# A decoder trunk on eight cores: attention's opening reordered, and the last combine with two norm buffers

## The chip, the cores and the metric

The kernel runs on one Trainium2 chip, on all eight of its cores. Each core takes one quarter of one of the two sequences; the cores don't talk to each other. The metric is the device time of the slowest core, in microseconds (us). Besides TensorE (matmuls), VectorE, ScalarE and GpSimd, each core has SyncE, which only issues transfers here. Transfers issued by GpSimd go through one queue (q0), those of SyncE through another (q1); both use the core's 16 DMA engines.

## The reference, cut to what matters

```python
h = concat([meta, x])                                   # (2, 16 + 8192, 1024) float32
h = h + short_conv_mixer(rms_norm(h, g0), w_in, conv_w, w_out)
h = h + hierarchical_moe(rms_norm(h, g1), ...)          # 32 experts, top 2 of one group
k, v = split(rms_norm(h, kv_norm_g) @ w_kv)             # rotary on k, 4 heads of 64
h = h + sliding_window_attention(rms_norm(h, attn_norm_g), w_q, w_o, sinks, k, v)
h = h + hierarchical_moe(rms_norm(h, g4), ...)
out = rms_norm(h, final_norm_g)[:, 16:]                 # meta tokens dropped

# attention: 128-token window; the sink joins the softmax's sum but carries no value
p = softmax(concat([s, sink]))[..., :-1]
# moe: out = sum over the two chosen experts of weight * (silu(t @ wg) * (t @ wu)) @ wd
```

## The kernel before

**Tiles and stages.** A core holds its 2178 tokens (2048 of its own, 130 of the piece before) in SBUF as `h`, features on the 128 partitions in 8 chunks, tokens along the free dimension. Work goes by tiles of 256 tokens (the first is shorter, 128 or 130) and blocks of 128. There are five stages with a barrier behind each of the first four: convolution and routing (0 to about 420 us), experts of layer 0 (to 791), attention with K and V and the routing of layer 1 (to about 1318), experts of layer 1 (to 1656), and the last combine with the final norm. The program is written per engine: each stage has a function for each of them, in which an instruction waits for semaphores and then runs, in the order written. Inside a stage an order of steps k is common to all engines, and each piece of a tile's work has a fixed step; a tile follows the one before by 8 steps in the convolution and attention, by 2 in the last combine.

**Rows of the experts.** The expert stages write their results into `ys` in DRAM. The combine fetches, for each block, the first and the second expert's rows with two indirect gathers issued by GpSimd (`gather_y`, L159; buffers `y1`, `y2`), scales the first on ScalarE (`ZMIX_act`, L1495), adds the second with its weight on VectorE (L1610), transposes the sum on TensorE in two halves (`ZADD_pe`, L1421, bank 6) and adds it to `h` on VectorE (L1604).

**Attention's opening.** The K and V weights (`wk`, `wv`, L968 and L969) are fetched at the end of the first expert stage, behind the last row scatter and ahead of the barrier, whose memset is L288. Behind the barrier GpSimd issues gathers 0 and 1, cos and sin of two tiles, the mask, and the Q and O weights (L1283, L1285), all in one queue, and then goes into its steps; gather 2 comes at step 3. VectorE first makes two tables `tab` from the mask (L1583), ScalarE overwrites their row 0 with the exponentials of the sinks (L1507), and only then does either begin step 0. Blocks 0, 1, 2, 3, 4 are combined from steps 0, 8, 10, 16, 18. Tile `ti` is squared at step 8 ti + 5 (L294), summed at + 6 (L298), its reciprocal root is made at + 7 (`RS_act`, L303 and L305). GpSimd multiplies it in (`XH_pool`, L1265), ScalarE makes `xk` from that (L1501) and GpSimd `xq` (`XQ_pool`, L1273). K is projected at + 10, V at + 11, the four parts of Q at + 12 to + 15 (L1360, L1371). All of these projections share bank 4; the V copies of ScalarE (L1486 to L1491, step + 11) free it for the first part of Q. Tile 0 has no Q. From step 12 on GpSimd also copies 54 pieces of expert weights to DRAM as bf16 (`copy_w`, L578), one in 1.44 steps.

**The last combine** gathers six blocks ahead, has the same chain for each block (L1683, L1718, L1704, L1726), and then per tile: square (L294), sum (L298), Ln and Exp into the one buffer `rstd` (L303, L305), and the product with gain and `rstd` into `ob`. VectorE makes `NV` = 5 of the 8 chunks, one instruction each (L1658); GpSimd makes the other 3 with one product over all three (L1672) and one scaling each (L1676). Then SyncE writes 1 MB (L1740), from two buffers in turn. ScalarE must wait for both engines' chunks of the tile before it may overwrite `rstd`.

**The convolution's start.** `conv_sp` fetches small constants, among them the router's weights and bias `wr` (L639) and `rb` (L640); `conv_pool` fetches `w_in` in eight parts of 768 KB (L654) and the tokens of the tiles. A step is one part of one tile (L682); ScalarE copies the gates out (L732, L734) and makes the first tap (L737), VectorE multiplies (L808) and adds the other taps (L792).

## Time and profile before

| what | value |
|---|---|
| runs of the kernel before | 1780.65, 1757.41, 1788.09 us (median 1780.65) |
| profiled execution, its own time | 1759.29 us |
| its span on the slowest core (core 3) | 1757.5 us |
| spans of the eight cores | 1726.7 to 1757.5 us |
| busy share on core 3: TensorE, VectorE, ScalarE, GpSimd | 72%, 48%, 42%, 42% |
| chain that ended last: TensorE, DMA, VectorE, issue, GpSimd, ScalarE | 38%, 23%, 15%, 11%, 8%, 4% |

The span is the time from the first to the last instruction of one core; the time of an execution is a little longer. A busy share is a mean over stages with different limits. The chain is read back from the last instruction: what released it, what released that, and so on.

### The profile page before, as it was taken

Reading aid. Unit: us, or ns where it says so; the run is one execution under the profiler, and the core shown is the slowest. Engines: PE = TensorE matmul, PEld = TensorE weight load, DVE = VectorE, ACT = ScalarE, POOL = GpSimd, SP = SyncE. Lnnn points to the kernel's source line nnn. Section 1 sums busy time; section 2 is a strip of 40 time slices with the busy share of each in tenths; the row PEclk is TensorE's granted clock in tenths of the full one; section 3 lists DMA queues with packets and bytes.
Section 4 is the critical chain, followed back from the end, with each engine's and each line's share of the span. In section 5 each row is a group of like instructions: output and inputs, shape, how many; then the busy total and the mean of one; then the engine's idle time right before and its main releaser. Section 6 shows DMA issues by size and latency. Waiting matters only on the chain.

```text
span 1757.5 us, 34125 instructions; the slowest of 8 cores (1726.7 to 1757.5 us)
## 1 busy us (share of the span) xinstructions
PE 1257.3 (72%) x11490; PEld 964.0 (55%) x11490; DVE 848.1 (48%) x1947; ACT 746.4 (42%) x1197; POOL 738.6 (42%) x920
## 2 busy tenths in 40 slices
PE   2898899963576976872568786778726877888553
PEld 2787788853464765651335564554524655666442
DVE  2567576655222222221357778777652322322277
ACT  2454354431232432332367766666412333333253
POOL 2011423234232433314687667664242333333387
PEclk8999899976798998985778888888857999999855
DMA  9998987982799898979877544445446899999695
GB/s 167 241 149 189 163 125 125 174 144 84 165 244 228 212 255 191 223 202 200 168 137 142 112 121 99 88 85 98 106 181 146 222 248 248 248 265 254 207 316 189
DMA packets 108973, 314.60 MB, mean 179 GB/s; under 512 B 36803, under 2 KB 47427, under 8 KB 98388
## 3 DMA queue, kind: packets, MB, share of 16 engines
q0 software_dynamic: 58800, 178.10, 56.0%
q1 hardware_dynamic: 50004, 134.33, 22.4%
q8 instruction: 96, 1.57, 0.4%
q14 instruction: 73, 0.60, 0.1%
HBM read 566.13 MB, written 163.58 MB: 415 GB/s over the span
## 4 chain that ended last, share of the span: by engine, by line
PE 38%; DMA 23%; DVE 15%; issue 11%; POOL 8%; ACT 4%; DVEq 1%; POOLq 0%; ACTq 0%; SPq 0%
DMA sb_arena<-wcat,sb_o_rw 11%; PE psb L1016 9%; PE psb L682 7%; DMA sb_wov<-wcat,sb_o_rw 6%; PE psb L1040 5%; PE psb L386 4%; PE psb L1360 3%; DMA ys<-sb_yh 3%; PE psb L694 2%; PE psb L979 2%; DMA sb_arena<-w_in 2%; POOL sb_xq L1273 2%; POOL sb_y L159 1%; PE psb L1411 1%; PE psb L298 1%
## 5 line engine op out<-in xcount | busy, mean ns | idle before, releaser
L1125 DVE TENSOR_TENSOR sb_hd<-psb,sb_sil 128x256 bf16<-128x256 f32 (+1 forms) x128 | 58.6, 458 | 481.0 <-PE psb L1016 448.4
L682 PE MATMUL psb<-sb_xnA,sb_arena 128*128 128x256 bf16 (+1 forms) x1728 | 204.3, 281 | 22.5 <-DVE sb_xnA L781 12.1
L682 PEld LDWEIGHTS psb<-sb_xnA,sb_arena 128*128 128x128 bf16 x1728 | 170.1, 104 | 46.6 <-issue 23.8
L1040 PE MATMUL psb<-sb_arena,sb_hd 128*128 128x512 bf16 (+1 forms) x640 | 166.5, 391 | 0.6 <-ACT sb_yo L1087 0.3
L1016 PEld LDWEIGHTS psb<-sb_xT,sb_arena 128*128 128x128 bf16 x2048 | 144.0, 99 | 25.9 <-issue 25.2
L1016 PE MATMUL psb<-sb_xT,sb_arena 128*128 128x160 bf16 x2048 | 156.1, 236 | 0.7 <-ACT sb_sil L1073 0.7
L1083 ACT ACTIVATE sb_yh<-psb 32x1024 f32<-32x1024 f32 x64 | 64.8, 1013 | 184.2 <-PE psb L1040 171.7
L159 POOL DMA_INDIRECT sb_xo<-xs,sb_o_rx x64 | 65.8, 1028 | 183.3 <-PE psb L979 140.9
L1016 PE MATMUL psb<-sb_xU,sb_arena 128*128 128x128 bf16 x1024 | 71.7, 235 | 76.6 <-DMA sb_arena<-wcat,sb_o_rw 76.6
L1073 ACT ACTIVATE sb_sil<-psb 128x256 f32<-128x256 f32 (+1 forms) x128 | 52.6, 411 | 168.3 <-PE psb L1016 163.5
L1016 PE MATMUL psb<-sb_xU,sb_wov 128*128 128x128 bf16 x1024 | 73.3, 238 | 70.5 <-DMA sb_wov<-wcat,sb_o_rw 70.2
L1064 ACT ACTIVATE sb_xT<-psb 128x1024 bf16<-128x1024 bf16 x64 | 65.5, 1024 | 123.7 <-PE psb L979 121.0
L1016 PEld LDWEIGHTS psb<-sb_xU,sb_arena 128*128 128x128 bf16 x1024 | 66.8, 107 | 90.4 <-issue 89.4
L1016 PEld LDWEIGHTS psb<-sb_xU,sb_wov 128*128 128x128 bf16 x1024 | 68.5, 108 | 83.9 <-issue 82.4
L163 POOL DMA_INDIRECT xs<-sb_xr,sb_slot x66 | 71.0, 1076 | 86.1 <-DVE sb_slot L484 41.4
L578 POOL DMA_DIRECT2D wb<-wcat x99 | 53.3, 545 | 98.3 <-PE psb L682 98.0
L1040 PEld LDWEIGHTS psb<-sb_arena,sb_hd 128*128 128x128 bf16 (+1 forms) x640 | 54.8, 100 | 71.0 <-issue 35.2
L159 POOL DMA_INDIRECT sb_y<-ys,sb_slot x66 | 71.8, 1088 | 40.3 <-PE psb L1421 20.9
L159 POOL DMA_INDIRECT sb_wov<-wcat,sb_o_rw x32 | 32.3, 1010 | 132.9 <-PE psb L1040 112.1
L1360 PE MATMUL psb<-sb_xq,sb_arena 128*128 128x256 bf16 x512 | 70.0, 297 | 23.6 <-POOL sb_xq L1273 12.5
L163 POOL DMA_INDIRECT ys<-sb_yo,sb_o_rx x64 | 64.4, 1007 | 53.4 <-ACT sb_yo L1087 37.9
L1134 DVE COPY sb_ym<-psb 128x1024 f32<-128x1024 f32 x64 | 78.1, 1221 | 17.0 <-PE psb L1040 16.5
(209 smaller groups left out, 2877.6 us busy)
## 6 DMA issues: line engine op xcount, KB each, us to landing
wb<-wcat POOLq DMA_DIRECT2D x99, 512.0 KB, 11.2
sb_arena<-wb SPq DMA_DIRECT2D x33, 1024.0 KB
ys<-sb_ym SPq DMA_DIRECT2D x64, 512.0 KB
sb_arena<-wcat POOLq DMA_DIRECT2D x31, 1024.0 KB
sb_arena<-wb SPq DMA_DIRECT2D x33, 512.0 KB
sb_xg<-xs SPq DMA_DIRECT2D x64, 256.0 KB
sb_arena<-wcat POOLq DMA_DIRECT2D x31, 512.0 KB
xs<-sb_zrow SPq DMA_DIRECT2D x1, 10240.0 KB, 119.0
```

The source lines that it names most:

```text
L159: return nc.gpsimd.indirect_dma_start(out=out, out_offset=None, in_=src, in_offset=bass.IndirectOffsetOnAxis(ap=idx, axis=0), bounds_check ...
L163: return nc.gpsimd.indirect_dma_start(out=dst, out_offset=bass.IndirectOffsetOnAxis(ap=idx, axis=0), in_=src, in_offset=None, bounds_check ...
L386: mm = nc.tensor.matmul(ps[:, 3584 + 64 * b:3584 + 64 * b + 36], lhsT=B["x32"][:, c, 128 * b:128 * b + 128], rhs=B["wr"][:, c, :], start=( ...
L578: nc.gpsimd.dma_start(out=dst, in_=src).then_inc(S("cp%d%d" % (l, i % 4)), 16)
L682: mm = nc.tensor.matmul(ph(bank, half, n), lhsT=wcol(j, c, part), rhs=xn[ti % 2][:, c, :n], start=(c == 0), stop=(c == NCH - 1))
L1016: mm = nc.tensor.matmul(ps[:, bank * 512 + f * n:bank * 512 + (f + 1) * n], lhsT=w_[:, col:col + 128], rhs=x_[:, c, 0:n], start=(c == 0), ...
L1040: mm = nc.tensor.matmul(ps[0:b - a, (bank + half) * 512:(bank + half + 1) * 512], lhsT=hd[G % 2][:, f, a:b], rhs=w_[:, col:col + 512], sta ...
L1064: nc.scalar.activation(out=xT[gm(l, i) % 5][:, :, 0:128], in_=ps[:, (n % 2) * 512:(n % 2) * 512 + 512].bitcast(BF16).rearrange("p (c x) -> ...
L1083: nc.scalar.activation(out=yh[g % 2][:], in_=ps[0:T2, 3072:4096], func=AF.Copy).then_inc(S("y67"), 1)
L1125: nc.vector.tensor_tensor(out=hd[G % 2][:, :, 0:n], in0=ps[:, 1536:1536 + 2 * n].rearrange("p (f x) -> p f x", f=2), in1=sil[G % 2][:, :, ...
L1134: nc.vector.tensor_copy(out=ym[g % 2][:], in_=ps[:, 2048:3072]).then_inc(S("ymc"), 1)
L1360: mm = nc.tensor.matmul(ph(4, half, n), lhsT=w3[:, c, col + half * 128:col + half * 128 + 128], rhs=x_[:, c, :n], start=(c == 0), stop=(c ...
```

## The change

1. The mask, the validity table `kvalid`, the scales `esc` and the two tables `tab` now live outside the attention stage. The mask is fetched in the convolution ahead of `w_in`'s third part; the other three transfers and the sinks' two rows are issued by SyncE behind `rb`. At the convolution's step 4 VectorE makes the tables and ScalarE the exponentials, from two rows that lie in buffers not yet in use there.
2. K and V weights are fetched behind the barrier, after gathers 0 and 1 and cos and sin. Gather 2 goes ahead of the Q weights, gather 3 between Q and O weights.
3. Block 1 is combined at step 5 instead of 8; blocks 1 and 2 are transposed into bank 7 and don't wait for a norm.
4. ScalarE's stage begins with an Ln of one column.
5. For tiles 0 and 1, VectorE does what `XH_pool` and `XQ_pool` did.
6. The weight copies of layer 1 begin at step 18 instead of 12.
7. Last combine: `NV` = 7, `rstd` has two buffers, and Ln waits for the chunks of the tile before the last.

```diff
@@ es: kept for the whole program
+        kvalid, esc, mask, tab = ...
@@ conv_sp
+                    nc.sync.dma_start(out=kvalid[:], in_=kbias_d.rearrange("p (v b) -> p v b", v=3)).then_inc(S("tab2"), 16)
+                    nc.sync.dma_start(out=esc[:], in_=esc_d[:]).then_inc(S("tab2"), 16)
+                    for i in range(2):
+                        nc.sync.dma_start(out=es32[i], in_=sinkrow_d[i:i + 1, :]).then_inc(S("tab2"), 16)
@@ conv_pool, for j in range(8)
+                        if j == 2:
+                            nc.gpsimd.dma_start(out=mask[:], in_=mask_d[:]).then_inc(S("tab"), 16)
@@ conv_act
+                        if k == 4:
+                            act.wait_ge(S("tab2"), 64)
+                            act.wait_ge(S("tabs"), 2)
+                            for i in range(2):
+                                nc.scalar.activation(out=tab[i][0:1, :], in_=es32[i], func=AF.Exp).then_inc(S("sinks"), 1)
@@ conv_dve
+                            if k == 4:
+                                dve.wait_ge(S("tab"), 16)
+                                for i in range(2):
+                                    nc.vector.tensor_copy(out=tab[i][:]..., in_=mask[:, 0:128]...).then_inc(S("tabs"), 1)
@@ moe_pool
-                    if l == 0:
-                        pool.wait_ge(S("down"), max(unit_m[(0, 29)], unit_o[(0, NOV[0] - 1)]) + 1)
-                        nc.gpsimd.dma_start(out=flat[:, 16384:18432], in_=wk_d[:]).then_inc(S("wk"), 16)
-                        nc.gpsimd.dma_start(out=flat[:, 18432:20480], in_=wv_d[:]).then_inc(S("wv"), 16)
@@ phase_stream
+                def z_step(b):
+                    ti = 0 if b == 0 else (b + 1) // 2
+                    return 5 if b == 1 else 8 * ti + 2 * (b - blk_of(0, ti))
+                def z_bank(b):
+                    return 7 if b in (1, 2) else 6
@@ stream_pool
                     load_cs(1)
-                    nc.gpsimd.dma_start(out=mask[:], in_=mask_d[:]).then_inc(S("tab"), 16)
+                    nc.gpsimd.dma_start(... wk_d[:]) ; nc.gpsimd.dma_start(... wv_d[:])
+                    gather_y(2)
                     ... wq, two parts
+                    gather_y(3)
                     ... wo, two parts
-                                if k == 8 * ti + 2 * (b - blk_of(0, ti)) + 3:
+                                if b > 1 and k == 8 * ti + 2 * (b - blk_of(0, ti)) + 3:
                                     gather_y(b + 2)
-                        for ti, hf in part_at(k, 7, 2, 0):
-                            XH_pool(ti, hf)
-                        for ti, hf in part_at(k, 9, 2):
-                            XQ_pool(ti, hf)
+                        for ti, hf in part_at(k, 7, 2, 2):
+                            XH(pool, ti, hf)
+                        for ti, hf in part_at(k, 9, 2, 2):
+                            XQ(pool, ti, hf)
-                            if k == 12 + 13 * x // 9:
+                            if k == 18 + 13 * x // 9:
                                 copy_w(1, x)
@@ stream_act
-                    act.wait_ge(S("tab2"), 64)
-                    act.wait_ge(S("tabs"), 2)
-                    for i in range(2): ... AF.Exp of the sinks
-                    act.wait_ge(S("sinks"), 2)
+                    nc.scalar.activation(out=rstd[:, 0:1], in_=epsb[:, 0:1], func=AF.Ln).then_inc(S("warm"), 1)
+                    act.wait_ge(S("warm"), 1)
@@ stream_dve
-                    ... the two tables
+                        for ti, hf in part_at(k, 7, 2, 0):
+                            if ti < 2:
+                                XH(dve, ti, hf)
+                        for ti, hf in part_at(k, 9, 2):
+                            if ti < 2:
+                                XQ(dve, ti, hf)
@@ phase_final
-                NV = 5
+                NV = 7
-                rstd = sb(st, "rstdF", [128, TW], F32)
+                rstd = [sb(st, "rstdF%d" % i, [128, TW], F32) for i in range(2)]
-                            act.wait_ge(S("fout"), NV * ti)
-                            act.wait_ge(S("foutp"), (NCH - NV) * ti)
-                            RS_act("F", ti, rstd, 6, TW)
+                            act.wait_ge(S("fout"), NV * (ti - 1))
+                            act.wait_ge(S("foutp"), (NCH - NV) * (ti - 1))
+                            RS_act("F", ti, rstd[ti % 2], 6, TW)
```

## Rows read from the trace of the kernel before

**Rows 1.** The slowest of the cores: span, mean granted clock.

```profile
core 3: 1757.5 us, clock 0.847
```

**Rows 2.** Chain of waits, attention's opening: start us, us, what.

```profile
785.26 5.86 DMA ys<-sb_yh
...
792.23 1.06 POOL sb_y L159
...
799.22 7.62 DMA sb_mask<-mask
...
809.06 2.01 ACT sb_tab L1507 x2
...
819.18 14.32 DMA sb_y<-ys,sb_slot
```

**Rows 3.** Timeline of the last combine: start us, us, engine, line, [idle before, releaser].

```profile
1690.30 2.11 POOL L159 DMA_INDIRECT sb_y<-ys,sb_slot  x1 [0.27 <-issue]
...
1708.84 0.47 ACT L303 ACTIVATE sb_rstdF<-psb,sb_epsb 128x256 f32<-128x256 f32 x1 [5.97 <-POOL sb_ob L1676]
...
1710.00 2.08 DVE L1658 SCALAR_TENSOR_TENSOR sb_ob<-sb_h,sb_gains_sb,sb_rstdF 128x256 f32<-128x256 f32 x5 [2.70 <-ACT sb_rstdF L305]
...
1714.15 1.74 POOL L1672 TENSOR_TENSOR sb_ob<-sb_h,sb_rstdF 128x768 f32<-128x768 f32 x1
...
1716.06 3.52 POOL L1676 TENSOR_SCALAR sb_ob<-sb_ob,sb_gains_sb 128x256 f32<-128x256 f32 x3 [0.17 <-POOL sb_ob L1672]
...
1719.73 0.47 ACT L303 ACTIVATE sb_rstdF<-psb,sb_epsb 128x256 f32<-128x256 f32 x1 [6.03 <-POOL sb_ob L1676]
...
1741.54 3.99 DVE L1658 SCALAR_TENSOR_TENSOR sb_ob<-sb_h,sb_gains_sb,sb_rstdF 128x256 f32<-128x256 f32 x5 [1.18 <-ACT sb_rstdF L305]
```

**Rows 4.** DMA issues of the convolution's start: KB each, us to landing.

```profile
sb_wr<-wr SPq DMA_DIRECT2D x1, 144.0 KB, 15.7
...
sb_rb<-rb SPq DMA_DIRECT2D x1, 18.0 KB, 28.5
```

**Rows 5.** Chain of waits, from the second experts' end.

```profile
1653.92 2.40 DMA ys<-sb_yh
...
1657.43 1.03 POOL sb_y L159
...
1658.74 5.44 DMA sb_y<-ys,sb_slot
```

**Rows 6.** DMA issues of attention's opening: number, KB each, median us to landing.

```profile
sb_arena<-wq POOLq DMA_DIRECT2D x2, 1024.0 KB, 16.9
sb_arena<-wo POOLq DMA_DIRECT2D x2, 1024.0 KB, 27.2
```

**Rows 7.** DMA queues of the last combine: packets, MB, share of 16 engines.

```profile
q0 software_dynamic: 4623, 16.78, 47.2%
q1 hardware_dynamic: 8387, 8.57, 26.3%
```

**Rows 8.** Timeline of attention's opening.

```profile
832.27 1.15 ACT L1495 ACTIVATE sb_y<-sb_y,sb_slotw 128x1024 f32<-128x1024 f32 x1 [6.20 <-DMA sb_y<-ys,sb_slot]
...
833.59 1.28 DVE L1610 SCALAR_TENSOR_TENSOR sb_y<-sb_y,sb_slotw 128x1024 f32<-128x1024 f32 x1 [3.85 <-DMA sb_y<-ys,sb_slot]
...
844.51 5.27 POOL L1265 TENSOR_TENSOR sb_arena<-sb_h,sb_rstdK 128x1024 f32<-128x1024 f32 x2 [2.10 <-ACT sb_rstdK L305]
...
851.83 3.57 PE L1360 MATMUL psb<-sb_xk,sb_arena 128*128 128x256 bf16 x16 [2.85 <-ACT sb_xk L1501]
...
859.15 0.47 ACT L1486 ACTIVATE sb_Vc<-psb,sb_kvalid 128x256 bf16<-128x256 f32 x1 [6.53 <-PE psb L1371]
...
862.72 3.33 PE L1360 MATMUL psb<-sb_xq,sb_arena 128*128 128x256 bf16 x16 [2.85 <-POOL sb_xq L1273]
```

**Rows 9.** Timeline of the convolution's start.

```profile
48.03 0.42 DVE L808 TENSOR_TENSOR sb_u<-psb,sb_gcs 128x256 f32<-128x256 f32 x1 [4.63 <-PE psb L682]
...
49.02 0.19 ACT L744 ACTIVATE sb_u<-sb_u 128x2 f32<-128x2 f32 x1
```

More of the change, by code:

```diff
@@ L128, in S @@
             if name not in made:
-                fresh = name.rstrip("0123456789") in SOFT or not spare
-                if name.startswith(("fy", "wx")):
-                    made[name] = loaded.pop()
-                else:
-                    made[name] = es.enter_context(nc.semaphore(name)) if fresh else spare.pop()
+                pool_of = loaded if name.rstrip("0123456789") in SOFT else spare
+                made[name] = pool_of.pop() if pool_of else es.enter_context(nc.semaphore(name))
             return made[name]
@@ L194, in build_program @@
         o_rw = [sb(es, "o_rw%d" % i, [128, NOV[i]], I32) for i in range(2)]
+        kvalid = sb(es, "kvalid", [128, 3, NKB], F32)
+        esc = sb(es, "esc", [128, 2], F32)
+        mask = sb(es, "mask", [128, 256], BF16)
+        tab = [sb(es, "tab%d" % i, [128, 1024], BF16) for i in range(2)]
         def cc(k):
@@ L338, in dispatch_act @@
                 if l == 0:
+                    act.wait_ge(S("sinks"), 2)
                     act.wait_ge(S("ssR"), D_)
@@ L629, in phase_conv @@
                 B = dispatch_buffers(st, 0, sb(st, "xn32", [128, NCH, TW], F32)[:, :, :])
+                es32 = [x_[0:1, :, :].rearrange("p c x -> p (c x)").bitcast(F32) for x_ in (B["sq"], B["xnb"])]
                 NS = 8 * NT0
@@ L804, in conv_dve @@
                             n = CONV_TILES[ti][1]
+                            if k == 4:
+                                dve.wait_ge(S("tab"), 16)
+                                for i in range(2):
+                                    nc.vector.tensor_copy(out=tab[i][:].rearrange("p (i x) -> p i x", i=8),
+                                                          in_=mask[:, 0:128].unsqueeze(1).to_broadcast([128, 8, 128])).then_inc(S("tabs"), 1)
                             dve.wait_ge(S("jval"), s + 1)
@@ L851, in phase_conv @@
                 retire(("ssA", "lnA", "rsA"), NT0)
-                retire_loads(["x%d" % ti for ti in range(NT0)], 16)
+                retire_loads(["x%d" % ti for ti in range(NT0)] + ["win%d" % j for j in range(8)], 16)
         def phase_moe(l):
@@ L1173, in phase_stream @@
                 cs = [sb(st, "cs%d" % i, [128, 2, TW], BF16) for i in range(2)]
-                kvalid = sb(st, "kvalid", [128, 3, NKB], F32)
-                esc = sb(st, "esc", [128, 2], F32)
-                mask = sb(st, "mask", [128, 256], BF16)
-                tab = [sb(st, "tab%d" % i, [128, 1024], BF16) for i in range(2)]
                 KA = sb(st, "KA", [128, R * 128], BF16)
@@ L1189, in phase_stream @@
                 PT = [sb(st, "PT%d" % i, [128, 1024], BF16) for i in range(3)]
-                es32 = [x_[0:1, :, :].rearrange("p c x -> p (c x)").bitcast(F32) for x_ in (xk, xq)]
                 rden = [sb(st, "rden%d" % i, [64, 512], F32) for i in range(2)]
@@ L1308, in stream_pool @@
                         for x in range(3 * len(COPIED[1])):
-                            if k == 12 + 13 * x // 9:
+                            if k == 18 + 13 * x // 9:
                                 copy_w(1, x)
                 def stream_sp():
-                    nc.sync.dma_start(out=kvalid[:], in_=kbias_d.rearrange("p (v b) -> p v b", v=3)).then_inc(S("tab2"), 16)
-                    nc.sync.dma_start(out=esc[:], in_=esc_d[:]).then_inc(S("tab2"), 16)
-                    for i in range(2):
-                        nc.sync.dma_start(out=es32[i], in_=sinkrow_d[i:i + 1, :]).then_inc(S("tab2"), 16)
                     nc.sync.dma_start(out=B["wr"][:], in_=wr_d[1].rearrange("(c p) f -> p c f", p=128)).then_inc(S("rw1"), 16)
@@ L1420, in ZADD_pe @@
                         c = hf * 4 + c4
-                        mm = nc.tensor.transpose(out=psum[6][:, c4 * 128:(c4 + 1) * 128], in_=y1[b % 2][:, c * 128:(c + 1) * 128], identity=ident[:])
+                        mm = nc.tensor.transpose(out=psum[z_bank(b)][:, c4 * 128:(c4 + 1) * 128], in_=y1[b % 2][:, c * 128:(c + 1) * 128], identity=ident[:])
                     mm.then_inc(S("zt"), 1)
@@ L1503, in stream_act @@
                 def stream_act():
-                    act.wait_ge(S("tab2"), 64)
-                    act.wait_ge(S("tabs"), 2)
-                    for i in range(2):
-                        nc.scalar.activation(out=tab[i][0:1, :], in_=es32[i], func=AF.Exp).then_inc(S("sinks"), 1)
-                    act.wait_ge(S("sinks"), 2)
+                    nc.scalar.activation(out=rstd[:, 0:1], in_=epsb[:, 0:1], func=AF.Ln).then_inc(S("warm"), 1)
+                    act.wait_ge(S("warm"), 1)
                     for k in range(STEPS):
@@ L1580, in stream_dve @@
                 def stream_dve():
-                    dve.wait_ge(S("tab"), 16)
-                    for i in range(2):
-                        nc.vector.tensor_copy(out=tab[i][:].rearrange("p (i x) -> p i x", i=8),
-                                              in_=mask[:, 0:128].unsqueeze(1).to_broadcast([128, 8, 128])).then_inc(S("tabs"), 1)
                     for k in range(STEPS):
@@ L1604, in stream_dve @@
                                         nc.vector.tensor_tensor(
-                                            out=h[:, hf * 4:hf * 4 + 4, tb:tb + 128], in0=psum[6][:, :].rearrange("p (c x) -> p c x", c=4),
+                                            out=h[:, hf * 4:hf * 4 + 4, tb:tb + 128], in0=psum[z_bank(b)][:, :].rearrange("p (c x) -> p c x", c=4),
                                             in1=h[:, hf * 4:hf * 4 + 4, tb:tb + 128], op=ALU.add).then_inc(S("zadd"), 1)
```

39 lines of the change are left out of this document (21 added, 18 removed).

## The prediction, made before the changed kernel was run

> **What bounds the kernel now.** I took the slowest core first [rows 1]: its span is 1757.5 us, 1.8 us less than that execution's own time of 1759.29 us. That time agrees with the lowest run shown (1757.41) and lies 21 us under the median (1780.65); the sum below is made against 1759.3. The chain of waits then says where the edited stages stand on the path. At the opening of attention it runs through a transfer of the mask, the sinks' exponentials and then one gather of 14.32 us; TensorE has nothing of the next stage to do until the first block is combined [rows 2]. The reader is to see that no engine is full there: tables, gathers and weights stand in one queue, in the order in which GpSimd wrote them. The second place is the last combine. Its timeline shows ScalarE standing 6 us before a norm, released by GpSimd, tile after tile [rows 3]. The third is the convolution's start, where small transfers wait long in full DMA engines [rows 4]. Both expert stages are untouched, and their time is carried over.
>
> **The barrier before attention.** It waits for the last rows of the expert output. In the first layer they took 5.86 us, with the K and V weights (two transfers of 512 KB) issued ahead of them; the same step of the second layer, with nothing ahead, took 2.40 us [rows 2, 5]. Moving the weights behind the barrier gives 3.4 us, so the first gather goes out at 792.2 - 3.4 = 788.8. The bounds are 0 and 3.5.
>
> **The tables.** Mask, sinks and their exponentials leave the path: 7.62 us from the mask's issue to its landing, and two ScalarE passes of 1.0 us that end at 811.1 [rows 2]. The first combine no longer starts then but when its rows land. The last combine shows a pair of gathers landing 6.8 us after the first issue, with a free queue (1657.4 to 1664.2) [rows 5]: 795.6 here. The load of ScalarE's table for Exp and Ln stays, but the one-column Ln brings it under that wait. So block 0 is combined some 15 us earlier. What is next late is not compute but the queue, and this decides.
>
> **The queue up to tile 1.** Tile 1 needs blocks 1 and 2, but ScalarE takes block 4's first scaling at step 18, ahead of the V copies of step 19 that free the bank for the first Q projection. I therefore price the landing of block 4. Before, everything from the first gather to the landing of block 2 took 833.5 - 792.2 = 41.3 us of a queue that was full all the time [rows 2]: gathers 0, 1 and 2, cos and sin, mask, 4 MB of Q and O weights. New in front of block 4 are K and V weights and the gathers 3 and 4. Two 1024 KB weights land at 16.9 us in the median and the next two at 27.2, so one costs 5.2 us [rows 6], and K and V together cost the same. All 32 gathers of the last combine kept the engines busy for 47.2% of 102 us, 1.5 us each [rows 7], so a block costs 3.0 and two cost 6.0. The mask was 128 small packets, at most 0.8 us. Block 4 lands at 788.8 + 41.3 + 5.2 + 6.0 - 0.8 = 840.5. Behind it stand the scaling (1.15) and the V copies of two blocks (eight of 0.5 us, overlapping, about 3 us): the first Q projection starts at about 845.5 instead of 862.7 [rows 8]. That is a gain of 17 us, the 3.4 of the barrier among it.
> The other side: were the queue no bound, the engines would set it. VectorE makes tile 1's normalized tile with two passes of at most 1.28 us each (the row with 128x1024 and two tensors in SBUF) where GpSimd took 5.27, and the second block's add no longer waits behind GpSimd's norm [rows 8]. Counting block 0 at 795.6, blocks 1 and 2 with their transposes to 820, square, sum and norm 5, XH and XK 5.6, K projection 3.6 and V 6.8, Q starts at 840.5: a gain of 22. At the low end each gather again takes 14.32 us behind weights that are now issued between them, and 9 are left. What tile 1 gains stays: each later tile follows the one before by order of steps, and the DMA engines have room behind 1000 us. The 54 weight copies, begun 6 steps later, end at step 94 of 109, before the attention's last tiles, so I cost them at nothing; if they ran into the last row scatters, it would be some 10 us, twice one weight's 5.2.
>
> **The last combine.** A tile has its end on three engines. Before, GpSimd paced it: four gathers 1.31 us apart (1657.43 to 1658.74) [rows 5], one pass of 1.74 and three of 1.17 make 10.5, and the norms stand 10.9 us apart (1708.84 to 1719.73) [rows 3]. After, GpSimd has one chunk, about 1.9 us. VectorE has two blocks of 1.28 + 1.28 and seven chunks. A chunk took 0.41 us alone (2.08 for five) and 0.80 (3.99) beside GpSimd's passes [rows 3]; I take 0.41, since GpSimd now hardly computes. That is 8.0 us a tile. The DMA engines need (47.2% + 26.3%) of 102 us over eight tiles: 9.4 us [rows 7]. So the pace is 9.4 instead of 10.9 on three intervals: 4.4 us. The tail's last two intervals (6.4 us) were norm, 1.74 and 3.12 us of GpSimd in series; with two buffers square, sum and norm (1.9 + 1.9 + 1.0) set 4.8: 3.2 us. The last tile ends with 2.9 us of VectorE instead of 4.9 of GpSimd: 2.0 us. In all 9 us. The bounds are 0 (a queue or VectorE in place of GpSimd) and 16 (the DMA sum of 75 us from 1659, and then one last tile).
> Here a lock could speak against the edit. One GpSimd gather took 2.11 us against 1.03 while VectorE ran a combine [rows 3]. If each of the 20 gathers after the first 12 were held so, it would be 22 us on GpSimd, which by then has 16 us to spare: 6 us of the 9 lost. The Trainium skill's "SBUF — State Buffer", section "SBUF: two separate sides", says the two engines hold one port pair exclusively, a VectorE op with two SBUF inputs only against a GpSimd op that reads SBUF; by that rule the chunks run alone once GpSimd's passes are gone, and the sum stays 9.
>
> **The convolution.** It takes on one mask transfer ahead of the third weight (128 packets, at most 0.8 us of the queue that its start waits for), four small transfers on SyncE, two VectorE copies (in a pause of 4.6 us) and two ScalarE passes of 1.0 us behind step 4's work at 49.0 [rows 9]. TensorE runs two steps ahead of ScalarE's copies, so most of these 2.0 us don't reach it: +1 us with the mask's share, between 0 and 2.8. These transfers must be there at 49. The router's bias, 128 small packets, took 28.5 us, 13 us more than the larger one ahead of it [rows 4]. Two further transfers of this kind end between 36 (at the larger one's pace, 1024 packets in 15.7 us) and 58.5. I take 45 and no stall; the bounds of a stall are 0 and +36 us, with all four at 13.3 us each.
> The Trainium skill's "DMA: Bandwidth & Descriptors", section "Queues, rings and completion order", has an engine alternate between queues at packet boundaries. By it the tables would each wait for a few weight packets and be in time; the 13 us of the bias leave that open.
>
> **Sum.** 1759.3 - 17 - 9 + 1 = 1734 us.
>
> **The rivals.** (B) Both ends better: the queue isn't the bound (22), the last combine reaches 16 and the table costs nothing, 1721. For it: the full queue of the opening held small packets that moved slowly. Against: one gather waited 14.32 us behind weights [rows 2]. (C) Attention's gain is taken back: gathers 3 and 4 behind weights, 9 us in place of 17, or 8 are lost in the later tiles; 1742. (D) The last combine stays where it is, because DMA and VectorE are as near as 9.4 and 8.0 to the 10.9: 1743. (E) Slower: the small tables on SyncE's queue land late, and ScalarE, in order, stands at step 4 with the copies of gates behind it; TensorE stops two steps later. With 13.3 us for each of the four behind the bias (31.9 us) they land at 85, a stall of 36 us in place of the 1: 1734 - 1 + 36 = 1769. It ends slower than before from a landing at 49 + 26 = 75. For it: the bias; against: two of the four are single rows. (F) The edit doesn't do what it says, because the combine of block 0 still waits for something other, as the row gather at 14.32: 1755.
>
> **How the numbers follow.** The forecast has 0.45, B 0.18, C 0.14, D 0.12, E 0.07, F 0.04. The forecast's own range is 1724 to 1746. The stated range, 1712 to 1765, takes in B, C, D and F, and the 21 us that the median before lies above its profiled execution, in part. Only about two per cent can be told from no change in this kernel; that line is at 1724 from the profiled time. B and the lower edge of the forecast are beyond it: with the scatter of runs 0.32 faster, 0.63 within, 0.05 slower.
>
> **What would show it.** The last rows before the barrier take under 3 us; no mask is in the chain after it; block 0's scaling starts some 8 us after the barrier; block 4's gathers land near 840 and the first Q projection starts 53 to 58 us after the barrier's end instead of 71; its lead is still there at the first router of attention and at the second expert stage. In the last combine norms stand 9 to 9.5 us apart, chunks take 0.41, and from barrier to end it is 92 us instead of 101. In the convolution ScalarE's Exp passes start at 49, and TensorE has no gap there. The prediction is wrong if the lead at the first Q projection is under 9 or is gone later, if VectorE's chunks still take 0.8, or if TensorE stops at step 7 of the convolution.

## The result and the profile after

The changed kernel took 1745.8 us in the median of 20 runs, the kernel before 1764.3 us in 20 runs beside it: a ratio of 0.9896, with a 95% interval of 0.9869 to 0.9922. It is 18.3 us, or 1.0%, faster: the interval excludes no change, but the gain lies inside the two per cent that the prediction had named as its line. The profiled execution took 1740.5 us against the 1759.3 us from which the sum started; the forecast was 1734, with a range of 1712 to 1765.

The table divides the span at GpSimd's first instruction behind each barrier (L288 or L289) and gives the mean of the eight cores in us. The expert stages scatter by some 5 us even where their code is the same (e2 and e4: 379.9 and 374.8), so a single pair of them shows nothing smaller.

```
kernel                     ratio to before, interval   conv  experts0+barrier  attention  experts1  last combine
before                     1                          411.7  374.9             520.9      336.9     100.4
after                      0.9896 [0.9869, 0.9922]    413.7  372.7             507.2      337.4      95.2
e1 combine alone           0.9976 [0.9946, 1.0005]    414.1  378.1             521.7      341.9      96.5
e2 opening alone           0.9931 [0.9891, 0.9971]    414.8  379.9             509.9      342.1     101.6
e3 gather 4 first          0.9876 [0.9836, 0.9916]    416.6  378.0             502.0      343.4      95.3
e4 three outputs           0.9876 [0.9829, 0.9923]    415.4  374.8             508.1      342.1      90.5
e5 share alone             0.9984 [0.9946, 1.0022]    414.4  380.8             520.6      342.8      96.3
e6 norm buffers alone      0.9969 [0.9931, 1.0008]    413.8  379.8             519.4      340.2      95.6
e7 K, V weights ahead      0.9926 [0.9880, 0.9972]    414.9  380.8             513.5      341.7      97.2
e8 norms on GpSimd         0.9926 [0.9886, 0.9965]    415.8  379.5             512.6      342.0      96.9
e9 tables at the opening   0.9963 [0.9916, 1.0011]    415.6  378.3             516.8      339.5      93.4
e10 block 1 late           0.9857 [0.9777, 0.9938]    415.3  376.6             508.1      340.9      95.6
e11 gathers first          0.9816 [0.9772, 0.9860]    416.0  376.3             500.1      342.1      90.8
e12 5 chunks, 3 outputs    0.9908 [0.9870, 0.9946]    416.4  377.3             508.5      343.1      95.2
```

**The barrier and attention's opening.** The chain of waits of core 3, the core of [rows 2], through the same stretch (start, us, what):

```profile
784.16 2.42 DMA ys<-sb_yh
...
789.00 6.73 DMA sb_y<-ys,sb_slot
...
819.23 25.30 DMA sb_y<-ys,sb_slot
```

The last rows take 2.42 us where they took 5.86 (in the mean of the cores 2.4 and 5.0), the mask is gone, and what ends last is now one gather of 25.3 us: block 4's, issued behind the Q and O weights. The timeline of the same core:

```profile
786.81 0.10 POOL L289 MEMSET sb_epsb<- 128x1 f32 x1 [3.33 <-DMA ys<-sb_yh]
...
786.99 1.28 ACT L1521 ACT_TABLE_LOAD   x1 [2.90 <-POOL sb_epsb L289]
...
794.24 1.15 ACT L1512 ACTIVATE sb_y<-sb_y,sb_slotw 128x1024 f32<-128x1024 f32 x1 [5.75 <-DMA sb_y<-ys,sb_slot]
...
842.08 1.15 ACT L1512 ACTIVATE sb_y<-sb_y,sb_slotw 128x1024 f32<-128x1024 f32 x1 [10.93 <-DMA sb_y<-ys,sb_slot]
...
847.21 3.42 PE L1376 MATMUL psb<-sb_xq,sb_arena 128*128 128x256 bf16 x16
```

The table load now lies under the first gather, block 0 is scaled 7.4 us behind the barrier, block 4 waits 10.9 us for its rows, and 5 us later Q starts. In the mean of the cores Q's first projection starts 57.9 us behind the barrier where it was 71.8. The lead of 13.9 us is 15.4 at tile 8's K projection and 13.7 at the stage's end.

**The convolution.** Timeline of core 3, then its DMA issues (KB each, us to landing):

```profile
41.50 0.75 DVE L822 COPY sb_tab<-sb_mask 128x1024 bf16<-128x1024 bf16 x2
...
41.83 18.44 PE L691 MATMUL psb<-sb_xnA,sb_arena 128*128 128x256 bf16 x198 [4.62 <-DVE sb_xnA L795]
...
47.45 1.05 ACT L776 ACTIVATE sb_tab<-sb_sqR 1x1024 bf16<-1x1024 f32 x1
```

```profile
sb_mask<-mask POOLq DMA_DIRECT2D x1, 64.0 KB, 20.4
...
sb_rb<-rb SPq DMA_DIRECT2D x1, 18.0 KB, 23.6
```

The Exp pass has no idle time ahead of it: the four small tables had landed by 47.4 us, behind a bias that took 23.6 us. TensorE's 198 matmuls run through without a break. The Trainium skill, "DMA: Bandwidth & Descriptors", section "Queues, rings and completion order", has each DMA engine take turns between the queues, one packet at a time. The landing by 47.4 us agrees with it; why the bias took 23.6 us stays open.

**The last combine.** Timeline of core 3:

```profile
1673.42 3.81 DVE L1674 SCALAR_TENSOR_TENSOR sb_ob<-sb_h,sb_gains_sb,sb_rstdF 128x256 f32<-128x256 f32 x7 [0.85 <-ACT sb_rstdF L306]
...
1675.98 0.96 POOL L1688 TENSOR_TENSOR sb_ob<-sb_h,sb_rstdF 128x256 f32<-128x256 f32 x1
...
1684.27 0.47 ACT L304 ACTIVATE sb_rstdF<-psb,sb_epsb 128x256 f32<-128x256 f32 x1 [0.63 <-DVE sb_ob L1674]
...
1693.74 0.47 ACT L304 ACTIVATE sb_rstdF<-psb,sb_epsb 128x256 f32<-128x256 f32 x1 [2.08 <-PE psb L299]
1693.92 3.58 DVE L1674 SCALAR_TENSOR_TENSOR sb_ob<-sb_h,sb_gains_sb,sb_rstdF 128x256 f32<-128x256 f32 x7 [2.92 <-DMA outT<-sb_ob]
1693.97 1.02 POOL L1688 TENSOR_TENSOR sb_ob<-sb_h,sb_rstdF 128x256 f32<-128x256 f32 x1 [0.78 <-DMA outT<-sb_ob]
1695.17 0.93 POOL L1692 TENSOR_SCALAR sb_ob<-sb_ob,sb_gains_sb 128x256 f32<-128x256 f32 x1 [0.17 <-POOL sb_ob L1688]
...
1701.21 0.73 POOL L1688 TENSOR_TENSOR sb_ob<-sb_h,sb_rstdF 128x256 f32<-128x256 f32 x1 [5.12 <-DMA outT<-sb_ob]
...
1704.51 0.47 ACT L304 ACTIVATE sb_rstdF<-psb,sb_epsb 128x256 f32<-128x256 f32 x1 [1.57 <-PE psb L299]
...
1709.94 2.84 DVE L1674 SCALAR_TENSOR_TENSOR sb_ob<-sb_h,sb_gains_sb,sb_rstdF 128x256 f32<-128x256 f32 x7
```

GpSimd no longer gates the norms, as it did in [rows 3], but two others do. VectorE stands 2.92 us until the transfer out of its output buffer has ended, and the norms are 9.5 and 10.8 us apart there. Behind that VectorE itself is full. The windows of the stage (us; busy time and count of PE, PEld, DVE, ACT, POOL; granted clock; DMA share; GB/s):

```profile
1681.00:1702.20 21.20, 11.18 (x52) 9.24 (x53) 18.28 (x29) 11.33 (x12) 13.25 (x13) 0.66 1.01 376
1702.20:1720.40 18.20, 11.22 (x54) 8.20 (x52) 18.14 (x35) 8.27 (x10) 4.72 (x5) 0.59 0.36 123
```

In the first stretch the DMA engines are full (1.01) and VectorE loses 2.9 us; in the second VectorE works 18.14 of 18.20 us, and the DMA engines only a third.

The chunks also show that the two engines hold each other up. Seven alone take 2.84 us, 0.41 each. At 1693.92 they take 3.58, 0.74 more, beside a GpSimd product with `rstd` (L1688) that takes 1.02 us there and 0.73 at 1701.21, with no chunk beside it: each engine is slower than alone. GpSimd's second pass, the scaling at 1695.17, also runs beside the chunks and costs them nothing (in six kernels, 658 chunks beside a scaling alone have a median of 0.47 us each, and 848 beside nothing have the same). At 1673.42 the seven take 3.81 us, with gathers beside them as well. The Trainium skill, "SBUF — State Buffer", section "SBUF: two separate sides", has the two engines hold one port pair exclusively when VectorE reads two SBUF inputs and GpSimd reads SBUF. The trace agrees for the product, and not for the scaling, by which the chunks were not lengthened.

### The profile page after: what moved, and what is told of

Its sections match the earlier page's. It is cut to its first block, busy times and chain, and to the rows that moved or that the text cites. A ratio compares the mean times of both kernels' runs of the same rounds, so it can differ in the third digit from the quotient of the medians.

```text
span 1739.4 us, 34122 instructions; the slowest of 8 cores (1710.9 to 1739.4 us)
## 1 busy us (share of the span) xinstructions
PE 1276.5 (73%) x11490; PEld 981.9 (56%) x11490; DVE 851.3 (49%) x1975; ACT 747.7 (43%) x1198; POOL 699.7 (40%) x892
## 4 chain that ended last, share of the span: by engine, by line
PE 42%; DMA 23%; DVE 15%; issue 10%; POOL 5%; ACT 3%; DVEq 1%; another core or an unknown queue 0%; POOLq 0%; ACTq 0%; SPq 0%
DMA sb_wov<-wcat,sb_o_rw 13%; PE psb L1031 11%; PE psb L691 7%; PE psb L1055 6%; DMA sb_arena<-wcat,sb_o_rw 4%; PE psb L388 4%; PE psb L1376 4%; DMA sb_y<-ys,sb_slot 2%; PE psb L994 2%; PE psb L703 2%; PE psb L1427 2%; DMA sb_arena<-w_in 2%; POOL sb_xq L1290 2%; PE psb L299 1%; DVE sb_rp L1559 1%
## 5 line engine op out<-in xcount | busy, mean ns | idle before, releaser
L691 PE MATMUL psb<-sb_xnA,sb_arena 128*128 128x256 bf16 (+1 forms) x1728 | 207.0, 283 | 20.3 <-DMA sb_arena<-w_in 11.4
L1031 PE MATMUL psb<-sb_xU,sb_wov 128*128 128x128 bf16 x1024 | 83.6, 257 | 75.7 <-DMA sb_wov<-wcat,sb_o_rw 75.7
L1031 PEld LDWEIGHTS psb<-sb_xU,sb_wov 128*128 128x128 bf16 x1024 | 77.7, 118 | 89.6 <-issue 88.6
L827 DVE TENSOR_TENSOR sb_u<-psb,sb_gcs 128x256 f32<-128x256 f32 (+1 forms) x72 | 29.4, 408 | 117.1 <-PE psb L691 88.0
```

Source lines behind the costliest of these rows:

```text
L691: mm = nc.tensor.matmul(ph(bank, half, n), lhsT=wcol(j, c, part), rhs=xn[ti % 2][:, c, :n], start=(c == 0), stop=(c == NCH - 1))
L1031: mm = nc.tensor.matmul(ps[:, bank * 512 + f * n:bank * 512 + (f + 1) * n], lhsT=w_[:, col:col + 128], rhs=x_[:, c, 0:n], start=(c == 0), ...
```

## The experiments

Where "five chunks" or "seven" is said, it is NV, VectorE's share of a tile's eight chunks. The runs left no work out.

**The two halves apart.** e1 has only the change in `phase_final`, on the kernel before; e2 everything but it.

```diff
# e1, on the kernel before
-                NV = 5
+                NV = 7
-                rstd = sb(st, "rstdF", [128, TW], F32)
+                rstd = [sb(st, "rstdF%d" % i, [128, TW], F32) for i in range(2)]
# e2, on the kernel after: these lines back to NV = 5, one rstd
```

> The kernel before with the last combine's change alone (7 chunks on VectorE, two norm buffers). If the combine's gain is its own, the stage behind the last barrier falls from 100.4 us (mean of the eight cores before) to about 95, as in the changed kernel, and the other four stages stay within 3 us of before: ratio 0.997. If the combine gained only because it started earlier or under another state of the DMA queues, it stays at 100.

> The changed kernel with the last combine of before (5 chunks, one norm buffer). Theory: the convolution takes some 2 us more, the first barrier to the second 2 to 3 less, attention 14 less (507 against 521 in the mean of the cores), and the last combine is back at 100: ratio about 0.992. Rival, that the two parts work on each other: attention's gain is then not 14 or the combine is not at 100.

Measured: 96.5 us of last combine in e1 (before 100.4), with attention as before (521.7); 0.9976, which alone can't be told from no change. e2 has 509.9 us of attention, 11 less than before where 14 were expected, and the old last combine (101.6), at 0.9931. The two gains, 0.24% and 0.69%, add to 0.93% against the 1.04% of both: within intervals of 0.3 to 0.4% to either side, the halves neither help nor hinder each other.

**Which gather binds attention's opening.** e3 issues gather 4 ahead of the O weights.

```diff
                     gather_y(3)
-                    for i in range(2):
-                        nc.gpsimd.dma_start(... wo_d, part i)
                     for k in range(STEPS):
                                     gather_y(b + 2)
+                                    if b == 2:
+                                        for i in range(2):
+                                            nc.gpsimd.dma_start(... wo_d, part i)
```

> The changed kernel with the O weights issued behind gather 4 instead of ahead of it. Theory, that the landing of block 4 behind the O weights sets the first Q projection: from the barrier's memset it starts 5 to 6 us earlier (55 instead of 60.4 us on core 3), and attention falls by the same 5 us, to about 502. Rival, that the engines' steps set it anyway, or that the lead is lost later: the first Q projection comes earlier by under 2 us, or attention stays at 507.

Measured: attention 502.0 us, 5.2 less than after. Block 4 is scaled 43.4 us behind the barrier instead of 53.8, but Q starts at 54.0 instead of 57.9. The chain of core 3 shows what came in its place (block 3's gather, behind the Q weights, with its scaling):

```profile
826.40 20.15 DMA sb_y<-ys,sb_slot
...
846.64 1.16 ACT sb_y L1513
```

So after the change it was block 4's gather that set Q's start, and of the 10.4 us taken off it 6.5 are covered by the next one. That the kernel gained 5.2 at the end of the stage from 3.9 at Q is near the scatter of stage means.

**A third output buffer.** e4 changes only that.

```diff
-                ob = [sb(st, "ob%d" % i, [128, NCH, TW], F32) for i in range(2)]
+                ob = [sb(st, "ob%d" % i, [128, NCH, TW], F32) for i in range(3)]
# and ti % 2, ti // 2 of ob and its semaphores to ti % 3, ti // 3
```

> The changed kernel with three output buffers in the last combine instead of two. Theory, that VectorE now waits for the output transfers of the tile before the last: those waits (2.9 us and more on core 3) go, and the stage falls from 95 to about 92. Rival, that the DMA engines or VectorE's own 8 us a tile bind: the wait moves to the gathers and the stage stays at 95 within 1.5 us.

Measured: last combine 90.5 us instead of 95.2, ratio 0.9876; the gain is larger than the 3 us expected. The waits of core 3 (us in total, times, longest), of the kernel after and then of e4:

```profile
DVE sb_ob L1674 <- DMA outT<-sb_ob: 2.9, 1, 2.9
```

```profile
DVE sb_ob L1674 <- DMA outT<-sb_ob: 1.0, 1, 1.0
```

The output buffers held up the chunks. Core 3 shows little of it: in the mean of the eight cores VectorE waits 5.0 us for output transfers in the kernel after and 0.5 us in e4, and these 4.5 us are nearly the 4.7 by which the stage became shorter. GpSimd, which waits for the same transfers (5.12 us in the row shown above), still waits 4.3 us in the mean of e4 (after: 7.3).

**The two parts of the last combine apart.** e5 has only seven chunks, e6 only the two norm buffers, each on the kernel before.

```diff
# e5
-                NV = 5
+                NV = 7
# e6
-                rstd = sb(st, "rstdF", [128, TW], F32)
+                rstd = [sb(st, "rstdF%d" % i, [128, TW], F32) for i in range(2)]
-                            act.wait_ge(S("fout"), NV * ti)
+                            act.wait_ge(S("fout"), NV * (ti - 1))
```

> The kernel before with 7 of 8 chunks on VectorE and still one norm buffer. Theory, that GpSimd's chunks set the pace and that output buffers bind behind them: the share gives the whole gain, and the last stage falls from 100.4 to 95 or 96. Rival, that the norm's wait for the tile before was what cost: it stays at 99 or more.

> The kernel before with two norm buffers and still 5 chunks on VectorE. Theory: the norms come earlier, but GpSimd, with 10.5 us of gathers and chunks a tile, keeps the pace, so only the tail gains: the last stage falls by 1 to 4 us, to 97 to 99. Rival: it falls to 95 as with the whole change.

Measured: 96.3 and 95.6 us. e5 came as expected; e6 did not, it is at the rival's number. Either part alone gives nearly all that both give; the seven kernels that have both parts and two output buffers spread from 93.4 to 97.2 us, so the three can't be ranked. The waits of core 3 in e5 (ScalarE) and e6 (VectorE) say why:

```profile
ACT sb_rstdF L303 <- DVE sb_ob L1658: 9.8, 3, 3.9
ACT sb_rstdF L303 <- POOL sb_ob L1676: 8.7, 2, 4.7
```

```profile
DVE sb_ob L1658 <- DMA outT<-sb_ob: 2.5, 3, 1.7
```

With one norm buffer the norm waits for the chunks, by 18.5 us in all, yet the stage is only 1.1 us longer than in the kernel after; with two it waits 3.5 us for them, and the output buffers come next.

**K and V weights ahead of the barrier again.**

```diff
# moe_pool, l == 0: back in
+                        pool.wait_ge(S("down"), ...)
+                        nc.gpsimd.dma_start(... wk_d) ; nc.gpsimd.dma_start(... wv_d)
# stream_pool: gone
-                    nc.gpsimd.dma_start(... wk_d) ; nc.gpsimd.dma_start(... wv_d)
```

> The changed kernel with K and V weights issued at the end of the first expert stage again, ahead of the barrier. Theory: the last rows before the barrier land in 5.9 us again instead of 2.4 (the barrier 3.5 later), and attention's queue is 5.2 us shorter in front of block 4, so attention falls by 4 to 5 us to about 503: net gain or loss under 1.5 us; the move by itself is worth nothing. Rival, that the barrier's 3.4 us are a gain of its own: attention stays at 507 and the whole is 3.5 slower.

This expectation missed. The queue in front of block 4 did not get shorter: its scaling stands 54.7 us behind the barrier (after 53.8) and Q at 59.0 (57.9). The windows of core 3 show where the 1 MB had been. In e7 (barrier at 796.3), then in the kernel after (barrier at 786.8) at the distance of e7's second and third window:

```profile
805.30:808.30 3.00, 0.13 (x1) 0.16 (x2) 1.28 (x1) 1.45 (x2) 0.00 (x0) 0.50 1.09 317
808.30:811.30 3.00, 2.05 (x8) 1.27 (x8) 0.69 (x1) 0.85 (x1) 0.00 (x0) 0.50 0.14 19
811.30:814.30 3.00, 0.74 (x4) 0.77 (x5) 1.91 (x2) 1.06 (x1) 1.98 (x2) 0.50 0.10 5
```

```profile
798.80:801.80 3.00, 1.09 (x4) 0.72 (x4) 1.66 (x3) 0.53 (x1) 0.66 (x1) 0.50 1.10 163
801.80:804.80 3.00, 2.06 (x13) 1.79 (x14) 1.29 (x2) 0.64 (x2) 2.59 (x4) 0.50 1.07 187
```

The DMA share falls to 0.14 and 0.10 for 6 us: the queue has run dry. The next entry is gather 2, and GpSimd can't issue it before TensorE has transposed block 0. The timeline of e7:

```profile
812.05 1.06 POOL L156 DMA_INDIRECT sb_y<-ys,sb_slot  x1 [7.82 <-PE psb L1440]
```

In the kernel after, K and V fill this hole and so cost nothing, while they are gone from in front of the last rows, which take 5.5 us in the mean of e7's cores and 2.4 in the kernel after. The expert stage with its barrier is 379.9 us in the mean of the four kernels that have them ahead (e1, e5, e6, e7) and 377.6 in that of the eight experiments that have them behind, spread over the same three sessions: 2.3 us, with a standard error of about 1. The 6 us by which attention is longer in e7 are only partly of the opening (1.1 at Q); the rest comes late, as the last section tells. So the rival is the nearer one: the gain at the barrier stands by itself, and moving the weights takes nothing from attention.

**The first tiles' norms on GpSimd again.**

```diff
-                        for ti, hf in part_at(k, 7, 2, 2):
+                        for ti, hf in part_at(k, 7, 2, 0):
                             XH(pool, ti, hf)
-                        for ti, hf in part_at(k, 9, 2, 2):
+                        for ti, hf in part_at(k, 9, 2):
                             XQ(pool, ti, hf)
# and VectorE's two loops gone
```

> The changed kernel with tile 0's and tile 1's normalized tiles on GpSimd again (XH and XQ). Theory, that block 4's landing sets the first Q projection: K of tile 1 comes 3 to 5 us later but still ahead of that landing, and attention stays at 507 within 2 us. Rival, that VectorE's faster pass is part of the gain: attention rises by 5 us or more.

Measured: the first K projections start 3.9 and 3.7 us later (26.5 and 47.7 us behind the barrier instead of 22.6 and 44.0), but Q starts at 58.7, 0.8 later: block 4's gather covers the rest. Attention is 5.4 us longer, of which 4 come as late as in e7. The half on K and Q held; attention did not stay at 507.

**The tables back at attention's opening.** e9 moves the mask, the three small tables, VectorE's copies and the Exp passes back; the order of gathers and weights stays.

```diff
+                    nc.gpsimd.dma_start(out=mask[:], in_=mask_d[:]).then_inc(S("tab"), 16)
                     nc.gpsimd.dma_start(... wk_d)
# stream_act, in place of the one-column Ln
+                    act.wait_ge(S("tab2"), 64)
+                    act.wait_ge(S("tabs"), 2)
+                    ... AF.Exp of the sinks, twice
# and both gone from the convolution
```

> The changed kernel with mask, sinks and tables fetched and made at attention's opening again (mask ahead of K and V weights). Theory: the first scaling starts 18 to 20 us after the memset instead of 7.4; gather 2, and the Q weights behind it on GpSimd, wait for block 0's transposes, so DMA stands idle for some 6 us and all behind comes later: attention rises by 7 to 12 us; the convolution falls by 1 to 2. Rival, that the queue hides the tables as it hides much else: attention within 3 us of 507.

Measured: the first scaling 17.5 us behind the barrier (after 6.5), Q at 67.6 (57.9), attention 516.8 (507.2), as expected. The chain of core 3 runs through the mask again:

```profile
812.90 6.04 DMA sb_mask<-mask
...
821.16 2.01 ACT sb_tab L1512 x2
...
848.50 24.47 DMA sb_y<-ys,sb_slot
```

The tables are 9.7 of the 13.9 us at Q. From 18 to 27 us behind the barrier the DMA engines of core 3 are nearly idle (share 0.02 to 0.17). The first combine's transposes release the gathers behind it: the gather in this chain lands 67.9 us behind the barrier (848.50 + 24.47 - 805.04), and its like in the kernel after 57.7 us (819.23 + 25.30 - 786.81). The convolution did not get shorter without them (415.6 us), against the expectation.

**Block 1's early step undone.**

```diff
-                    return 5 if b == 1 else 8 * ti + 2 * (b - blk_of(0, ti))
+                    return 8 * ti + 2 * (b - blk_of(0, ti))
-                    return 7 if b in (1, 2) else 6
+                    return 6
```

> The changed kernel with block 1 combined at step 8 and all blocks transposed in bank 6 again. Theory: gather 3 is issued some 8 us later, but behind 2 MB of Q weights that are still in transfer then, so block 4 lands when it did: attention within 2 us of 507. Rival, that the early block 1 keeps the queue fed: attention rises by 5 us.

Measured: block 1's scaling 17.6 us behind the barrier instead of 10.5, and attention 508.1, as expected. This part of the change gives nothing that shows.

**All that gained, together.** e11 is the kernel after with gather 3 ahead of the Q weights, gather 4 ahead of the O weights and three output buffers; e12 asks whether the third output buffer makes seven chunks needless.

```diff
# e11, besides e3's and e4's edits
                     gather_y(2)
+                    gather_y(3)
                     for i in range(2):
                         nc.gpsimd.dma_start(... wq_d, part i)
-                    gather_y(3)
# e12, on e4
-                NV = 7
+                NV = 5
```

> The changed kernel with gather 3 ahead of the Q weights, gather 4 ahead of the O weights, and three output buffers in the last combine. Theory (the queue's order sets attention's opening): block 3, whose scaling stands at step 16 ahead of tile 1's input to K, lands some 10 us earlier; K of tile 1 starts at about 41 us from the memset instead of 44, the first Q projection at 51 instead of 58, and attention falls from 507 to about 499; the last stage is at 90.5; together 12 to 13 us less than the changed kernel, ratio to before 0.98. Rival, that other waits take over behind block 4: attention is not under 502.

> The changed kernel with three output buffers, two norm buffers and only 5 chunks on VectorE. Theory, that with room for outputs GpSimd's 10.5 us a tile still bind when it has three chunks: the last stage is at 96 or more, against 90.5 with seven chunks. Rival, that the output buffers were the whole matter: it is at 91 to 92.

Measured for e11, close to what was expected: Q at 52.3 us, attention 500.1, last combine 90.8; 1742.7 us in the median against 1774.7 of the kernel before beside it, 0.9816 [0.9772, 0.9860]. The kernel after has no run beside e11; over the kernel before, it gained 1.0% and e11 1.8%, with intervals that don't overlap. The timeline of e11's core 3 (barrier at 793.3) has block 4 no longer just ahead of Q:

```profile
835.27 1.15 ACT L1513 ACTIVATE sb_y<-sb_y,sb_slotw 128x1024 f32<-128x1024 f32 x1 [1.22 <-DMA sb_y<-ys,sb_slot]
...
845.79 1.91 PE L1377 MATMUL psb<-sb_xq,sb_arena 128*128 128x256 bf16 x16 [1.90 <-ACT sb_Vp L1505]
```

e12 took 95.2 us for the last combine, 4.7 more than e4 and 0.8 under the expected 96. The groups of core 3 (count, busy, mean ns), e12 and then e4:

```profile
L1692 POOL TENSOR_SCALAR sb_ob<-sb_ob,sb_gains_sb 128x256 f32<-128x256 f32 x24 | 26.0, 1094 | 1.4 <-POOL sb_ob L1688 1.4
L1734 DVE SCALAR_TENSOR_TENSOR sb_y<-sb_y,sb_slotw 128x1024 f32<-128x1024 f32 x16 | 24.2, 1515 | 17.5 <-ACT sb_y L1699 17.3
L1674 DVE SCALAR_TENSOR_TENSOR sb_ob<-sb_h,sb_gains_sb,sb_rstdF 128x256 f32<-128x256 f32 x40 | 21.4, 597 | 3.6 <-ACT sb_rstdF L306 3.6
```

```profile
L1674 DVE SCALAR_TENSOR_TENSOR sb_ob<-sb_h,sb_gains_sb,sb_rstdF 128x256 f32<-128x256 f32 x56 | 25.2, 518 | 3.1 <-ACT sb_rstdF L306 1.5 <-DMA outT<-sb_ob 1.0 <-issue 0.5
L1734 DVE SCALAR_TENSOR_TENSOR sb_y<-sb_y,sb_slotw 128x1024 f32<-128x1024 f32 x16 | 20.5, 1279 | 19.3 <-ACT sb_y L1699 17.0 <-issue 2.3
L1692 POOL TENSOR_SCALAR sb_ob<-sb_ob,sb_gains_sb 128x256 f32<-128x256 f32 x8 | 7.4, 926 | 1.4 <-POOL sb_ob L1688 1.2 <-PE psb L1720 0.2
```

With sixteen chunks fewer VectorE works 45.6 us in its chunks and combines (21.4 + 24.2), against 45.7 (25.2 + 20.5) with all of them. What the share saves VectorE, it loses again as each chunk and combine takes longer (0.60 and 1.52 us instead of 0.52 and 1.28) beside the longer GpSimd passes. And the stage ends on GpSimd: in the mean of the cores its last pass ends 90.6 us behind the barrier in e12, 3.0 after VectorE's, where in e4 VectorE ends last, at 85.8. So five chunks with three outputs are no better than seven with two.

## Why the prediction was right, and which term was off

The direction and the places were as forecast; the gain was 18.3 us by the ratio and 18.8 between the profiled executions, where the sum said 25. By its own steps:

**The barrier, 3.4 us.** The row of core 3 fell by 3.44 (5.86 to 2.42), as forecast. In the mean of the cores it fell by 2.6 (5.0 to 2.4): the slowest core showed more than the mean. The stage means give 2.3.

**The tables.** Right: block 0 is scaled 6.5 us behind the barrier in the mean, 13.1 earlier than before. Undone alone (e9), they cost 9.7 us at Q.

**The queue up to tile 1, Q at 53 to 58 us.** Q started at 57.9, 13.9 us earlier; with the barrier 16.2, where the sum had 17. The sum's mechanism, the landing of block 4 behind a full queue, is shown by e3, and the place agrees: 53.8 us against the 52.5 that the sum implies (840.5 less 788.0). From 9 to 54 us behind the barrier the DMA engines of core 3 were busy for the whole time (share 1.05), K and V's transfers among it. What the sum did not look at is that gather 2 waits for the first combine: e7 shows that without K and V the queue runs dry there, and block 4 comes no earlier. So the 5.2 us that it priced for them are right in the kernel as it stands only because they fill this hole, and that part of the agreement is luck.

**The lead is kept.** Right: 13.9 at Q, 15.4 at tile 8, 13.7 at the end. Kernels with the same opening start Q at 57.9 to 59.5 us (after, e2, e4, e12). Over all kernels with the change's opening (after, e2, e4, e12: 508.4) against all with the old one (before, e1, e5, e6: 520.7) it is 12.3. With the barrier's 2.3 this makes 14.6 of the 17.

**The last combine, 9 us.** This is the mis-sized term: it gave 5.2 (100.4 to 95.2), and 5.3 over the pooled kernels (101.0 in before and e2; 95.7 in after, e1, e3, e7, e8, e9 and e10). The sum had three parts. The starts of the norms behind the stage's first instruction, in the mean of the eight cores, size them:

```
norm of tile     0     1     2     3     4     5     6     7    end
before          30.9  40.9  51.9  62.9  69.3  76.9  83.3  89.6  100.4
after           31.6  37.3  44.0  52.4  65.3  74.0  80.7  85.8   95.2
e4              31.8  37.7  44.6  52.2  61.6  69.4  75.8  81.0   90.5
```

The steady part was put at 4.4 us and gave 4.0 (tile 4, 69.3 to 65.3), but not at the forecast's even pace of 9.4: the norms are 5.7, 6.7 and 8.4 us apart up to tile 3 and then 12.9, so that 10.5 us of lead at tile 3 shrink to 4.0 at tile 4. That the sum of this part agrees is luck. The last tile's end was put at 2.0 and gave 1.4 (10.8 to 9.4). The tail was put at 3.2 and gave nothing: from tile 4's norm to tile 7's it takes 20.5 us after 20.3 before. There the sum had freed the norm from GpSimd and asked only what square, sum and norm need. What it left out is the two output buffers, which the two norm buffers run into (e4: 4.7 us, 3.7 of them by tile 4's norm), and VectorE, which carries the tail's combines and seven chunks a tile and on core 3 is full, 18.14 of 18.20 us. The bound of 0 to 16 held it.

**The convolution, 1 us.** The eight experiments with the tables in it have 415.6 us, those without (e1, e5, e6) 414.1, and e9, also without, 415.6. So it is between 0 and 1.5, and no stall; between before and after it was 2.0. Together the terms give 14.6 + 5.3 - 1.5 = 18.4 us, where 18.3 were measured.

**The rivals.** E (late tables, slower) is refuted by the Exp pass that didn't wait. F is refuted by the first scaling. C had the right place, gathers behind weights, with too high a price: 25.3 us for block 4's gather, and 8.3 us of attention (508.4 to 500.1) recovered by e11, but this lies on top of the gain, which was not taken back. D had half of its mechanism: VectorE and the DMA engines did bind, from tile 3 on. B needed a queue that doesn't bind, and e3 shows that it does.

## What to carry to other kernels

Ahead of a stage's first use, sort a queue by when each transfer is needed, and price it with its holes: a transfer whose issue waits for compute leaves one, and a weight that fits in costs nothing. Before giving an engine's result a second buffer, ask which buffer binds next; here either half of the last combine's change gave nearly all, and the third output buffer as much again. And size a share between VectorE and GpSimd by rows in which both are at work: here the passes of one lengthened those of the other.

## What the runs showed of the hardware

**Late stretches at half clock.** In e7 and e8 tile 6's K projection is 1.0 us behind that of the kernel after, and then some 4 us more are lost: e7 is 1.0 behind at tile 7 and 4.8 at tile 8, e8 3.1 and 5.0. Core 0 of e7, two windows at that place, and those of the kernel after at the same distance from the barrier:

```profile
1148.20:1155.20 7.00, 5.54 (x32) 4.91 (x31) 6.94 (x16) 4.80 (x5) 5.03 (x6) 0.67 0.78 211
1155.20:1162.20 7.00, 7.00 (x32) 5.13 (x33) 1.27 (x4) 0.21 (x1) 1.88 (x3) 0.50 0.67 75
```

```profile
1134.50:1141.50 7.00, 5.55 (x48) 4.28 (x45) 6.88 (x15) 6.08 (x6) 6.01 (x7) 1.00 0.38 150
1141.50:1148.50 7.00, 7.00 (x58) 4.92 (x58) 4.97 (x14) 4.04 (x6) 2.89 (x5) 1.00 1.05 152
```

TensorE is busy for all 7.00 us in both, but does 32 matmuls at a granted clock of 0.50 (1.2 GHz) where it does 58 at 1.00 (2.4 GHz); in the window ahead, 5.54 and 5.55 us busy, the clock had already fallen to 0.67 in e7. The 32 routing matmuls (L388), which stand at this place in both, take 6.88 us there and 3.66 on core 0 of the kernel after. The time from tile 7's K projection to tile 8's is 47.4, 50.2 or 51.1 us by core in the kernel after, 50.9 in e8, and 50.3 or 54.2 in e7; the cores with 47.4 us had a mean granted clock of 0.89 to 0.93 in that stretch, those with 54.2 had 0.78. Whether the edits of e7 and e8 shift the work into such a stretch or chance does is open; no run repeats it. It is why not all of the 5 to 6 us of attention in these two can be put down to their edits.

**A gather held by VectorE.** From the timeline of the last combine after the change:

```profile
1679.80 1.27 DVE L1734 SCALAR_TENSOR_TENSOR sb_y<-sb_y,sb_slotw 128x1024 f32<-128x1024 f32 x1
1679.90 2.03 POOL L156 DMA_INDIRECT sb_y<-ys,sb_slot  x1 [0.27 <-issue]
```

GpSimd's gathers there take 0.99 us alone, and this one, beside a VectorE combine, 2.03, as the 2.11 of [rows 3]. On core 3 twelve of the 32 are lengthened, by 6.7 us in all; the prediction had feared 22.
